# Sums of second feed-forward weights formed by accumulating transfers instead of VectorE

**Trace summary.** How to read it: one execution, slowest core, us unless ns; L and a number is a source line. 1 busy time by engine, 2 the same in 40 slices (tenths; PEclk the granted TensorE clock), 3 DMA queues, 4 the chain that set the end, 5 groups by cost and what they waited for, 6 DMA issues and landing times.

```text
span 1066.1 us, 15182 instructions
## 1 busy us (share of the span) xinstructions
PE 1052.3 (99%) x5249; PEld 892.5 (84%) x5249; DVE 776.2 (73%) x1075; ACT 536.6 (50%) x809; POOL 99.0 (9%) x90
## 2 busy tenths in 40 slices
PE   7999999999999999999999999999999999999997
PEld 6888889998888888888888888899888888888885
DVE  7845886878757758758787568777884784785687
ACT  3433666565355355355634247655643642652654
POOL 5200232100000000000002003221000000000003
PEclk9999999999999999999999999999999999999999
DMA  7432023031521420430333410311234134125122
GB/s 289 159 118 79 2 60 120 6 122 40 195 81 39 175 101 23 174 119 38 121 134 147 158 40 21 109 52 48 80 120 156 40 101 175 39 82 194 40 80 79
DMA packets 17378, 105.47 MB, mean 99 GB/s; under 512 B 2016, under 2 KB 2704, under 8 KB 5792
## 3 DMA queue, kind: packets, MB, share of 16 engines
q1 hardware_dynamic: 15984, 98.70, 25.6%
q0 software_dynamic: 1184, 5.86, 1.7%
q10 hardware_dynamic: 144, 0.07, 0.0%
HBM read 101.49 MB, written 2.10 MB: 97 GB/s over the span
## 4 chain that ended last, share of the span: by engine, by line
PE 98%; DMA 1%; DVE 0%; POOL 0%; ACT 0%; DVEq 0%; issue 0%; SPq 0%; POOLq 0%; ACTq 0%
PE bank L457 19%; PE bank L458 18%; PE bank L459 18%; PE bank L798 9%; PE bank L797 9%; PE bank L796 9%; PE bank L739 4%; PE bank L725 2%; PE bank L466 1%; PE bank L636 1%; PE bank L637 1%; PE bank L526 1%; PE bank L533 1%; PE bank L540 1%; DMA w_raw<-in_weights 1%; PE bank L649 1%
## 5 line engine op out<-in xcount | busy, mean ns | idle before, releaser
L457 PE MATMUL bank<-h_hi,w_hi 128*128 128x512 f32 (+1 forms) x688 | 257.8, 375 | 0.0
L458 PE MATMUL bank<-h_lo,w_hi 128*128 128x512 f32 (+1 forms) x688 | 257.5, 374 | 0.0
L459 PE MATMUL bank<-h_hi,w_lo 128*128 128x512 f32 (+1 forms) x688 | 257.4, 374 | 0.0
L796 PE MATMUL bank<-w_hi,hid_hi 128*128 128x512 f32 x448 | 174.4, 389 | 0.0
L798 PE MATMUL bank<-w_hi,hid_lo 128*128 128x512 f32 x448 | 174.3, 389 | 0.0
L797 PE MATMUL bank<-w_lo,hid_hi 128*128 128x512 f32 x448 | 174.3, 389 | 0.0
L1233 DVE TENSOR_TENSOR w_lo<-w_raw,w_hi 128x2048 fp32r<-128x2048 f32 x62 | 141.9, 2288 | 39.2 <-ACT w_hi L912 32.7
L912 ACT CAST w_hi<-w_raw 128x2048 fp32r<-128x2048 f32 x56 | 107.1, 1913 | 85.6 <-PE bank L798 61.5
L457 PEld LDWEIGHTS bank<-h_hi,w_hi 128*128 128x128 f32 x688 | 129.5, 188 | 23.1
L458 PEld LDWEIGHTS bank<-h_lo,w_hi 128*128 128x128 f32 x688 | 129.5, 188 | 23.1
L459 PEld LDWEIGHTS bank<-h_hi,w_lo 128*128 128x128 f32 x688 | 129.5, 188 | 23.1
(11 more groups left out here) (180 smaller groups left out, 1648.1 us busy)
## 6 DMA issues: line engine op xcount, KB each, us to landing
w_raw<-in_weights SPq DMA_DIRECT2D x63, 1024.0 KB, 4.8
w_third<-in_weights SPq DMA_DIRECT2D x23, 1024.0 KB, 4.7
rows<-in_rows POOLq DMA_DIRECT2D x4, 1024.0 KB, 4.8
w_raw<-in_weights SPq DMA_DIRECT2D x4, 512.0 KB, 9.4
out_h<-x SPq DMA_DIRECT2D x8, 256.0 KB, 2.0
x<-in_x SPq DMA_DIRECT2D x3, 512.0 KB, 10.8
dft<-in_dft SPq DMA_DIRECT2D x2, 512.0 KB, 6.5
qk_gain<-in_qk_gain POOLq DMA_DIRECT2D x3, 192.0 KB, 3.4
```

The source lines that it names most:

```text
L457: pe.matmul(dst, s_hi, m_hi, start=first, stop=False)
L458: pe.matmul(dst, s_hi, m_lo, start=False, stop=False)
L459: return pe.matmul(dst, s_lo, m_hi, start=False, stop=last)
L796: pe.matmul(bank[dst + t][:], s_hi, m_hi, start=start, stop=False, skip_group_check=goes_on)
```

**Timings so far.**

| | before |
|---|---|
| median of two runs | 1065.99 us |
| lowest and highest run | 1065.83, 1066.15 us |
| span of the profiled execution | 1066.1 us |
| PE busy | 1052.3 us (99%) |
| DVE busy | 776.2 us (73%) |
| ACT busy | 536.6 us (50%) |
| POOL busy | 99.0 us (9%) |
| HBM read | 101.49 MB |
| share of the chain that ended last that is PE | 98% |

**Task.**

```python
# D_MODEL = 1024, SEQ = 512, D_FF = 4096, DEPTH = 2, all float32
for l in range(DEPTH):
    ...
    h = layer_norm(DN_ALPHA * h + mix @ w_out[l], ln1_g[l], ln1_b[l])
    ffn = jnp.square(jax.nn.relu(h @ w1[l])) @ w2[l]
    h = layer_norm(DN_ALPHA * h + ffn, ln2_g[l], ln2_b[l])
```

**Patch.** VectorE's four sums per chunk go. GpSimd instead issues four transfers per chunk that read a weight block from HBM and add it to what stands in the destination in SBUF: B12 onto B11 gives T1, B22 onto that gives T2, B21 onto that gives T4 (one semaphore, `chain_landed`), and B22 onto B12 gives T3 (`pair_landed`). Each waits for the low half of the operand that its destination held before, T3's for its block to have landed. As these transfers add where VectorE subtracted, signs are turned in the sums of hidden tiles and in the additions of products to the result's second half. ScalarE's casts wait for the new semaphores. GpSimd's loop over layers is unrolled.

```diff
--- before.py
+++ after.py
@@ -91,7 +91,7 @@
 
 
 PER_LAYER = dict(
-    w_hi=MLP0 + CHUNKS * CHUNK_OPERANDS, w_lo=MLP0 + CHUNKS * CHUNK_OPERANDS, w_sum=4 * CHUNKS, gained_hi=3, gained_lo=3, w_hi_part=2 * (PARTS - 1), w_lo_part=2 * (PARTS - 1), products=MLP_G0 + CHUNKS * CHUNK_G,
+    w_hi=MLP0 + CHUNKS * CHUNK_OPERANDS, w_lo=MLP0 + CHUNKS * CHUNK_OPERANDS, gained_hi=3, gained_lo=3, w_hi_part=2 * (PARTS - 1), w_lo_part=2 * (PARTS - 1), products=MLP_G0 + CHUNKS * CHUNK_G,
     turned=4 * TOK, h_hi=4 * TOK, h_lo=4 * TOK,
     stats=6, moments=3, row_sum=5, neg_mean=5, row_square=5, var_ready=8, rstd=8, centred=16, normed=16, rows=32,
     param=32,
@@ -305,6 +305,8 @@
         first_spread = sem("first_spread")
         w_landed = [sem(f"w_landed{s}") for s in range(RAW)]
         third_landed = sem("third_landed")
+        chain_landed = sem("chain_landed")
+        pair_landed = sem("pair_landed")
         ident_landed = sem("ident_landed")
         const_landed = sem("const_landed")
         sem("table")
@@ -900,8 +902,10 @@
 
             def split_in_chunk(l, c, i):
 
-                if i in (T1, T2, T3, T4):
-                    act.wait_ge(sems["w_sum"], l * (4 * CHUNKS) + c * 4 + ((T1, T2, T3, T4).index(i) + 1))
+                if i in (T1, T2, T4):
+                    act.wait_ge(chain_landed, l * (48 * CHUNKS) + c * 48 + 16 * ((T1, T2, T4).index(i) + 1))
+                elif i == T3:
+                    act.wait_ge(pair_landed, l * (16 * CHUNKS) + c * 16 + 16)
                 elif i in (B22, B21):
                     act.wait_ge(third_landed, l * (48 * CHUNKS) + c * 48 + (16 if i == B22 else 32))
                 elif i == W3:
@@ -1232,24 +1236,6 @@
                 dve.wait_ge(sems["w_hi"], operand(l, c, i + 1))
                 dve.tensor_tensor(w_lo[:, SLOT[i % CHUNK_OPERANDS], :], raw_of(i),
                                   w_hi[:, SLOT[i % CHUNK_OPERANDS], :].bitcast(F32), ALU.subtract).then_inc(sems["w_lo"], 1)
-
-            def sum_weights(l, c, i):
-
-                first, second = w_raw[:, 0, :], w_raw[:, 1, :]
-                dst, a, b = {T1: (first, second, first), T2: (first, w_third[:], first), T3: (second, w_third[:], second),
-                             T4: (first, w_third[:], first)}[i]
-                if i == T1:
-                    dve.wait_ge(sems["w_lo"], operand(l, c, B11 + 1))
-                    dve.wait_ge(w_landed[1], l * (16 * LANDED[1]) + c * 48 + 16 * (MLP0 // RAW + 3))
-                elif i == T2:
-                    dve.wait_ge(sems["w_lo"], operand(l, c, T1 + 1))
-                    dve.wait_ge(third_landed, l * (48 * CHUNKS) + c * 48 + 16)
-                elif i == T3:
-                    dve.wait_ge(sems["w_sum"], l * (4 * CHUNKS) + c * 4 + 2)
-                else:
-                    dve.wait_ge(sems["w_lo"], operand(l, c, T2 + 1))
-                    dve.wait_ge(third_landed, l * (48 * CHUNKS) + c * 48 + 32)
-                dve.tensor_tensor(dst, a, b, ALU.subtract).then_inc(sems["w_sum"], 1)
 
             def split_part(l, b, part):
 
@@ -1635,15 +1621,20 @@
                                 dve.wait_ge(sems["hidden_sum"], l * (16 * CHUNKS) + c * 16 + 4 * i + after)
                             dve.tensor_tensor(hid_sum[:, dst - S1, :], a, b, op).then_inc(sems["hidden_sum"], 1)
 
+                        def negative_sum(dst, a, b, after):
+                            dve.wait_ge(sems["hidden_sum"], l * (16 * CHUNKS) + c * 16 + 4 * i + after)
+                            dve.scalar_tensor_tensor(out=hid_sum[:, dst - S1, :], in0=a, scalar=-1.0, in1=b, op0=ALU.mult,
+                                                     op1=ALU.subtract).then_inc(sems["hidden_sum"], 1)
+
                         so_far = {k: hid_sum[:, k - S1, :] for k in (S1, S2)}
                         if i:
 
                             dve.wait_ge(sems["hidden_lo"], l * (12 * CHUNKS) + c * 12 + 3 * i)
                         dve.wait_ge(sems["hidden_square"], l * 32 + c * KT + 2 * i + 2)
-                        sum_(S1, a21, quarter[A22], ALU.add, None)
+                        sum_(S1, quarter[A22], a21, ALU.subtract, None)
                         sum_(S3, quarter[A11], a21, ALU.subtract, None)
-                        sum_(S2, so_far[S1], quarter[A11], ALU.subtract, 1)
-                        sum_(S4, quarter[A12], so_far[S2], ALU.subtract, 3)
+                        negative_sum(S2, so_far[S1], quarter[A11], 1)
+                        negative_sum(S4, so_far[S2], quarter[A12], 3)
                         hidden_high(3 * i + 2)
                         dve.tensor_tensor(hid_lo[:, i, A12:A22 + 1, :], y[:, 1, :].rearrange("p (a n) -> p a n", a=2),
                                           hid_hi[:, i, A12:A22 + 1, :].bitcast(F32), ALU.subtract).then_inc(sems["hidden_lo"], 1)
@@ -1659,7 +1650,7 @@
                         dve.wait_ge(sems["products"], l * PER_LAYER["products"] + c * CHUNK_G + (MLP_G0 + 8 + ready + t))
                         dve.wait_ge(sems["added"], l * PER_LAYER["added"] + c * CHUNK_ADDS + (32 if before is None else 32 + before + t + 1))
                         xs = x[:, tile + t, half * BANK:(half + 1) * BANK]
-                        dve.tensor_tensor(xs, bank[dst + t][:], xs, ALU.add).then_inc(sems["added"], 1)
+                        dve.tensor_tensor(xs, xs, bank[dst + t][:], ALU.subtract if half else ALU.add).then_inc(sems["added"], 1)
 
                     def stats_of(tile, half, after):
                         wait(dve, l, "added", 32 + CHUNK_ADDS * (CHUNKS - 1) + after + 1)
@@ -1679,13 +1670,10 @@
                     first_quarter(1)
                     low(B11)
                     other_quarters(1)
-                    sum_weights(l, c, T1)
                     first_quarter(2)
                     low(T1)
                     other_quarters(2)
-                    sum_weights(l, c, T2)
                     first_quarter(3)
-                    sum_weights(l, c, T3)
                     low(T2)
                     other_quarters(3)
                     add(0)
@@ -1694,7 +1682,6 @@
                     add(2)
                     add(3)
                     low(T3)
-                    sum_weights(l, c, T4)
                     low(B21)
                     add(4)
                     add(5)
@@ -1813,7 +1800,7 @@
             split_low_part(0, 1, 3)
             load_params(0)
             layer_norm_rstd(0, 3)
-            with pool.Fori(0, DEPTH) as l:
+            for l in range(DEPTH):
                 wait(pool, l, "qk_eps", TOK)
                 power(qk_r[:].rearrange("p t h -> p (t h)"), qk_ss[:].rearrange("p t h -> p (t h)"), TOK * QK_HEADS)\
                     .then_inc(sems["qk_rstd"], 1)
@@ -1854,9 +1841,28 @@
                 layer_norm_rstd(2 * l + 1, 2)
                 load_params(l + 1)
 
+                def add_block(dst, b, landed):
+                    pool.dma_start(dst, w_in[bass.ds(l * BLOCKS + b, 1)].rearrange("a p n -> p (a n)"), accum_op=ALU.add)\
+                        .then_inc(landed, 16)
+
+                for c in range(CHUNKS):
+                    b12, b22, b21 = (MLP0 + c * CHUNK_BLOCKS + n for n in (5, 6, 7))
+
+                    def split_up_to(i):
+                        pool.wait_ge(sems["w_lo"], operand(l, c, i + 1))
+
+                    split_up_to(B11)
+                    add_block(w_raw[:, 0, :], b12, chain_landed)
+                    pool.wait_ge(w_landed[1], l * (16 * LANDED[1]) + c * 48 + 16 * (MLP0 // RAW + 3))
+                    add_block(w_raw[:, 1, :], b22, pair_landed)
+                    split_up_to(T1)
+                    add_block(w_raw[:, 0, :], b22, chain_landed)
+                    split_up_to(T2)
+                    add_block(w_raw[:, 0, :], b21, chain_landed)
+
                 wait(pool, l, "hidden_lo", 12 * CHUNKS)
                 load_rows(2 * l + 2)
-                with pool.If(l < DEPTH - 1):
+                if l < DEPTH - 1:
                     layer_norm_rstd(2 * l + 2)
             pool.wait_ge(sems["rows"], 16 * 2 * DEPTH)
 
```

**After the run.** Change in run time: +1.6%.

The changed kernel takes 1083.6 us (median of two runs, 1082.19 and 1085.01) against 1065.99 us: a ratio of 1.0163, 95% interval 1.014 to 1.0186. Four more runs of it beside the later experiments gave 1084.63 us and a ratio of 1.0181 (1.0164 to 1.0198) to the kernel before on the same chip. So it is slower, by 1.6 to 1.8%, clear of the uncertainty. The profiled execution spans 1080.4 us, 14.3 us more than before.

A forecast was written before the change was run, and what follows sets the result against it. The prediction took TensorE, busy in 99% of the span, to bound the kernel. Nothing from VectorE's sums, 0 us from the transfers' latency and about 1 us for chance delays gave 1067 us, range 1061 to 1130 us.

The forecast's parts named there:

- sum of 0 us: Whole kernel: the likeliest case gains and loses nothing, plus about 1 us for chance delays.
- VectorE is off the path: Feed-forward chunks: VectorE has idle time, so taking away 32 sums of 2.29 us, 73 us in all, gains nothing.
- The chain and its limit: Mid-layer chunk: T2 follows T1, its cast precedes the last hidden tile; no loss while each transfer stays under 8.8 us.
- The transfer: GpSimd's accumulating transfer of 1,024 KB: estimated at 7.4 us, against 4.8 us for a plain one.
- The doubling: Accumulating transfer: it also reads its destination, so the bytes' 2.6 us were counted twice.
- One chunk taken for all eight: Feed-forward part: the fit of 7.4 us under 8.8 us, loss 0 us, worked out on the one chunk shown.
- The rival, a slow adder: Accumulating transfers take 12 us, T2 6.4 us late in eight chunks, 51 us, kernel 1117 us; slower by over 2%: 0.38.
- The time: Whole kernel: 1067 us, range 1061 to 1130 us, with 0.60 on staying within 2%.

**Why the prediction was right in its mechanism and wrong in its sum of 0 us.**

**Main cause.** The changed kernel is 17.6 us slower (1083.6 against 1066.0 us) because in the first chunk of each layer the chained sums come too late. ScalarE waits in order for T2's transfer, only then takes the last hidden tile out of its bank, and TensorE waits 3.4 to 4.2 us for that bank and then runs part of the next products at half the granted clock: 6.9 and 5.2 us longer stretches in the two first chunks. With VectorE forming the sums in those two chunks alone, the kernel took 1071.7 us. What remains comes from the last chunk of a layer, where the rows' load queued behind T4's accumulating transfer slows B21's plain load from 4.9 to 8.7 us, and TensorE waits up to 1.6 us for B21 (2.8 us in a second profile); with the rows loaded after B21 it took 1077.6 us, and with both edits 1066.19 us.

**VectorE is off the path, the 73 us of sums taken from it bring nothing: right.** VectorE's busy time fell by 71 us and nothing got faster. With the two bad places mended, 53 us less of VectorE's work gave a ratio of 1.0003 (0.9994 to 1.0013).

**The chain and its limit: right.** The prediction said that T1 and T2 follow each other in two transfers, that T2's cast holds back hidden tile 7, and that a step of up to 8.8 us costs nothing. The chain of waits of the changed kernel shows these links in this order. In steady chunks the step was about 8.3 us (0.3 us to the issue, 8.0 to the landing) and their stretches of half products stayed at 37.85 us. The second chunk of layer 1 shows the limit itself: its transfers took 8.9 us for T1 and 8.0 for T2, 17.6 us in two steps with the ways to the issue, against a limit of 2 x 8.8 = 17.6, and its stretch was 37.92 us. When T2's cast was moved behind tile 7, that wait vanished from every chunk (though the kernel went to 1099.66 us, as T4's transfer then met B21's load in all of them).

**The transfer: low by 0.6 us, the step by 0.9 us.** The prediction put an accumulating transfer of 1,024 KB at 7.4 us, 2.2 us fixed and the 2.6 us of the bytes twice. It took 8.0 us, and 0.3 us more from the semaphore to the issue. The doubling was close: an accumulating transfer took 5.5 us of all DMA engines, a plain one 2.9 us. The Trainium skill, "Collectives: The Full Stack", section "The bandwidth ceiling: the fold count and why AG ≠ RS ≠ AR", puts the cost of a collective's reducing step down to its two source reads and not to the addition, and gives a ratio of 1.93 to a step that only copies. This trace agrees in the ratio, with 5.5 / 2.9 = 1.9, for a transfer within one core; no run here shows which of the two, reads or addition, makes it. The 0.9 us are made up of three like parts: the way to the issue (0.3), the bytes (5.5 instead of 5.2) and the fixed part (2.5 instead of 2.2).

**One chunk taken for all eight: the step that failed.** The prediction's "That fits, with little to spare: sum of the likeliest case 0 us" was worked out on a chunk in mid-layer. In a layer's first chunk T1's transfer is issued 18.9 us ahead of the first half product instead of 21.4, so the margin of about half a microsecond for each of the two steps was overdrawn before any other cause. And there the transfer took 10.97 and 10.22 us, mostly because B22's plain load was in flight; with that load held back until T1 had landed it took 8.33 and 8.79 us, the stretches shrank by 2.7 and 3.2 us, and the kernel took 1079.1 us. In place of a loss of 0 us the first chunks lost 12.1 us. That the rest of the 6.9 and 5.2 us comes from the shorter front is worked out from the trace and not shown by a run of its own.

**Nothing on other users of the DMA engines: left out.** The prediction weighed one transfer's latency and never asked which plain loads run at the same time. Some half of the first cost comes from there (B22's load beside T1's transfer), and all of the second (B21's load beside T4's transfer and the rows').

**The rival, a slow adder (transfers of 12 us, T2 late by 6.4 us in each of eight chunks, 1117 us): not what happened.** T2 was late by the way it told, but in two chunks alone and with transfers of 8.0 us in the other six (8.9 for T1 in one of them).

**The time.** 1083.6 us lies in the range of 1061 to 1130 us, 16.6 us above the forecast of 1067. Staying within 2% was held likeliest and came true at 1.6 to 1.8%, but as a matter of luck: the sum behind it had no loss in it, and single runs reached 1086.7 us, about half a microsecond short of 2%.

**What to carry to other kernels.**

Where a change puts latency on a chain that has little slack, look for the chunk with the least slack, here the first of a layer, and work the sum out there: the steady chunk hides it. Before adding transfers, list what else is in flight at that time; here an accumulating transfer took the DMA engines' time 1.9 times as long as a plain one, and it slowed its neighbours as they slowed it. Work taken from an engine that isn't the bottleneck was worth nothing here (VectorE, 73% busy), while ScalarE, which works in order and had to wait for the new result, held up a tile that didn't need it. Moving that wait only helps if what starts after it can also come later.

**What was not expected of the hardware.**

- An accumulating transfer of 1,024 KB took 8.0 us from issue to landing, and packet time worth 5.5 us of all 16 DMA engines, where a plain one took 4.8 and 2.9 us. T1's transfer was not slowed by T3's, issued 2.3 us later on the same queue (8.0 us in chunk 6, as long as T2's with nothing behind it, 7.9 us); T3's took 11.0 us from its issue.
- With T4's transfer in flight, B21's plain load of 1,024 KB took 7.7 to 9.1 us instead of 4.8, and T4's transfer 8.4 to 10.1 us instead of 8.0 (T2's cast moved back, six chunks). T1's transfer with the loads of B12 and B22 in flight took 10.2 and 11.0 us.
- Of two plain loads issued 0.6 us apart on one queue (B12's and B22's, before the change) the first took 4.8 us, as if alone, and the second 8.2 us.
- A gap of 3.35 us on TensorE was followed by 3.4 us at half the granted clock (1.2 GHz), which cost about 1.7 us beside the gap. The length of the gap alone did not decide it. With B22's load held back, a gap of 2.4 us was followed by 1.1 us at full clock and then 3.4 us at half, and one of 1.7 us by no fall. With T2's cast moved back, a gap of 3.44 us was followed by no fall at all, as these windows of its first chunk show (us, busy times, PEclk, DMA share, GB/s):

```profile
272.02:275.46 3.44, 0.01 (x1) 0.00 (x0) 2.34 (x2) 2.86 (x2) 0.00 (x0) 1.00 0.02 7
275.46:279.00 3.54, 3.54 (x15) 2.92 (x16) 3.54 (x4) 0.00 (x0) 0.00 (x0) 1.00 0.66 234
```

- The changed kernel scatters more (1082.2 to 1086.7 us over its six runs) than the one before (1065.2 to 1066.6 over twenty-two): the wait at B21's product in the last chunk of a layer was 0.3 and 1.6 us in one profile and 1.1 and 2.8 in the other.
